# Transposes by DMA in the first block, and another order of work in the last

## The diff under test

- Tiles 4 to 7 and the keys of block 0 are transposed by DMA from SyncE's queue, as in the later blocks. Their TensorE transposes and the copies out of PSUM are gone. SyncE no longer waits for the first gate weights before this; the loads of `fgbc` and of tiles 8 and on follow the transposes.
- At the start, the first forget gate alone is done in halves around the transposes of tile 3; the engines' orders are adapted.
- In every block the first token tile's output projection does seven of its eight products in both halves before it waits for the last mixed row.
- In the last block the gates GZB 3 and GZA 0 go to the banks `ob` and `sx`, the masks come ahead of `final(4 * j - 1)`, the state update of the last tile, which nothing reads, is left out, and some norms change places.

```diff
         def xn_home(t):
-            return xn[t % 2][:] if t < 8 or t % 4 < 2 else em[t % 2][:].bitcast(BF16)
+            if t < 4 or t % 4 < 2:
+                return xn[t % 2][:]
+            return ((rso, rsc) if t < 8 else em)[t % 2][:].bitcast(BF16)
...
+        def z_ring(j, g, sub):
+            if j == NB - 1 and (g, sub) in ((GZB, 3), (GZA, 0)):
+                return ob if g == GZB else sx
+            return ps
...
         def hT_ready(t):
-            if t < 8:
-                return (v_hT if t % 2 else a_hT), t // 2 + 1
-            return d_hT[t % 4], 16 * (t // 4 - 1)
+            if t < 4:
+                return ((v_hT, 1), (v_hT, 2), (a_hT, 1), (v_hT, 3))[t]
+            return d_hT[t % 4], 16 * (t // 4)
...
             load_x(0)
             sp.dma_start(out=gbc[:], in_=ng_d).then_inc(d_gbc, 16)
-            sp.wait_ge(d_w[GU], 16)
+            for t in range(4, 8):
+                transpose_x(t)
+            for h in range(4):
+                transpose_k(0, h)
             sp.dma_start(out=fgbc[:], in_=fg_d).then_inc(d_fgbc, 16)
...
+            def first_outproj(j):
+                order = z_order(j)
+                halves = []
+                for hf in range(2):
+                    bank, prev = ps.put(("out", 4 * j, hf))
+                    if prev:
+                        pe.wait_ge(*read(prev))
+                    if j == 0 and hf == 0:
+                        pe.wait_ge(d_wo, 16)
+                    for n in range(7):
+                        if hf == 0:
+                            pe.wait_ge(v_mix, 8 * j + n + 1)
+                        pe.matmul(bank[:], mixT[:, order[n], 0:128], wout[:, order[n], hf * 512:(hf + 1) * 512],
+                                  start=(n == 0), stop=False)
+                    halves.append(bank)
+                pe.wait_ge(v_mix, 8 * j + 8)
+                for hf in range(2):
+                    pe.matmul(halves[hf][:], mixT[:, order[7], 0:128], wout[:, order[7], hf * 512:(hf + 1) * 512],
+                              start=False, stop=True).then_inc(ps.full, 1)
...
             pe.wait_ge(d_cb, 16)
-            for t in range(4):
+            for t in range(3):
                 transposes(t)
+            first_forget(0)
+            transposes(3)
+            first_forget(1)
+            for h in range(1, 4):
+                inproj(0, GF, h)
             for h in range(4):
-                forget_half(h, 0)
-                forget_half(h, 1)
-            first_values(0)
-            transposes(4)
-            first_values(1)
-            first_values(2)
-            transposes(5)
-            first_values(3)
-            inproj(0, GQ, 0)
-            transposes(6)
-            inproj(0, GQ, 1)
-            transposes(7)
-            inproj(0, GQ, 2)
-            inproj(0, GQ, 3)
+                first_values(h)
+            for h in range(4):
+                inproj(0, GQ, h)
             for j in range(NB - 1):
                 for i in range(4):
-                    if j == 0:
-                        k_tokens(j, i)
                     inproj(j + 1, GF, i)
...
             inproj(j, GGB, 3)
+            sum_c(j, 2)
             sum_o(j, 2)
-            update(j, 3)
-            sum_c(j, 2)
             inproj(j, GZB, 0)
...
-            final(4 * j - 1)
-            gate_y(j, 0)
             mask_scores(j, 0)
             mask_scores(j, 1)
+            gate_y(j, 0)
             gate_u(j, 1)
             mask_scores(j, 2)
             update(j, 0)
             mask_scores(j, 3)
+            final(4 * j - 1)
```

More of the change, by code:

```diff
@@ L146, in build_nc @@
             sem("a_tanh"), sem("a_v"), sem("a_ln"), sem("a_en"), sem("a_dec"), sem("a_ep"))
-        a_kt, a_R, a_u, a_z, a_ssq2 = sem("a_kt"), sem("a_R"), sem("a_u"), sem("a_z"), sem("a_ssq2")
+        a_R, a_u, a_z, a_ssq2 = sem("a_R"), sem("a_u"), sem("a_z"), sem("a_ssq2")
         a_osq, a_oln, a_ors = sem("a_osq"), sem("a_oln"), sem("a_ors")
@@ L157, in build_nc @@
         v_mix, v_add, v_fin = sem("v_mix"), sem("v_add"), sem("v_fin")
-        v_v = sem("v_v")
         p_halo = sem("p_halo")
@@ L210, in read @@
                 return hT_ready(4 * j + i)
[L211 to L214, removed]
+            return {GF: a_tanh, GV: a_v, GQ: v_q, GU: a_u, GGC: v_cu, GGB: v_y, "sc": v_scm, "o": v_on,
+                    "so": a_ors, "sc2": a_crs}[kind], n
         def sp_program(sp):
@@ L242, in transpose_x @@
                 sp.wait_ge(v_xn, t + 1)
-                if t % 4 == 0:
+                if t >= 8 and t % 4 == 0:
                     sp.wait_ge(ps.full, ps.get((GZB, t // 4 - 2, 3))[1])
@@ L249, in transpose_k @@
             def transpose_k(j, h):
-                if h == 0:
+                if j and h == 0:
                     sp.wait_ge(sx.full, sx.get(("u", j - 1, 3))[1])
@@ L291, in transposes, with first_forget @@
                 ins.then_inc(ring.full, 1)
-            def forget_half(sub, hf):
+            def first_forget(hf):
                 if hf == 0:
-                    bank, prev = ps.put((GF, 0, sub))
-                    pe.wait_ge(d_wp[sub], 16)
-                else:
[L299 to L302, removed]
+                    bank, prev = ps.put((GF, 0, 0))
+                    pe.wait_ge(d_wp[0], 16)
+                else:
+                    bank, _ = ps.get((GF, 0, 0))
+                for t in (2 * hf, 2 * hf + 1):
+                    pe.wait_ge(*hT_ready(t))
                 ts = slice(hf * 256, hf * 256 + 256)
                 for k in range(8):
-                    ins = pe.matmul(bank[:, ts], wp[:, sub, k, :], hT[0][:, k, ts],
-                                    start=(k == 0), stop=(k == 7))
+                    ins = pe.matmul(bank[:, ts], wp[:, 0, k, :], hT[0][:, k, ts], start=(k == 0), stop=(k == 7))
                 if hf:
@@ L310, in inproj @@
             def inproj(j, g, sub):
-                bank, prev = ps.put((g, j, sub))
+                ring = z_ring(j, g, sub)
+                bank, prev = ring.put((g, j, sub))
                 if prev:
                     pe.wait_ge(*read(prev))
-                if j == 0 and g == GQ:
-                    pe.wait_ge(d_wp[8 + sub], 16)
+                if j == 0 and g in (GF, GQ):
+                    pe.wait_ge(d_wp[4 * WP.index(g) + sub], 16)
                 elif j == 0 and sub == 0:
@@ L318, in inproj @@
                 if g == GF and sub == 0:
-                    for t in range(4 * j + (2 if j == 1 else 0), 4 * j + 4):
+                    for t in range(4 * j, 4 * j + 4):
                         pe.wait_ge(*hT_ready(t))
@@ L327, in inproj @@
                                     start=(k == 0), stop=(k == 7))
-                ins.then_inc(ps.full, 1)
+                ins.then_inc(ring.full, 1)
             def first_values(h):
@@ L350, in v_tile @@
                 ins.then_inc(ps.full, 1)
[L352 to L361, removed]
             def scores(j, i):
@@ L379, in update @@
                 if i == 0:
-                    pe.wait_ge(a_v, 4 * j + 2)
-                if i == 0 and j == 0:
-                    pe.wait_ge(v_v, 2)
-                if j == 0:
-                    pe.wait_ge(a_kt, i + 1)
-                elif i == 0:
+                    pe.wait_ge(a_v, 4 * j + 4)
                     for h in range(4):
-                        pe.wait_ge(d_kt[h], 16 * j)
+                        pe.wait_ge(d_kt[h], 16 * j + 16)
                 for h in range(4):
@@ L428, in outproj @@
                     pe.wait_ge(*read(prev))
-                if j == 0 and i == 0 and hf == 0:
-                    pe.wait_ge(d_wo, 16)
                 for n, k in enumerate(z_order(j)):
-                    if i == 0 and hf == 0:
-                        pe.wait_ge(v_mix, 8 * j + n + 1)
                     ins = pe.matmul(bank[:], mixT[:, k, i * 128:(i + 1) * 128],
@@ L436, in outproj @@
                 ins.then_inc(ps.full, 1)
+            def first_outproj(j):
[17 more added lines that the diff above has]
+                              start=False, stop=True).then_inc(ps.full, 1)
             pe.wait_ge(d_cb, 16)
-            for t in range(4):
+            for t in range(3):
                 transposes(t)
-            for h in range(4):
-                forget_half(h, 0)
-                forget_half(h, 1)
-            first_values(0)
-            transposes(4)
-            first_values(1)
-            first_values(2)
-            transposes(5)
-            first_values(3)
-            inproj(0, GQ, 0)
-            transposes(6)
-            inproj(0, GQ, 1)
-            transposes(7)
-            inproj(0, GQ, 2)
-            inproj(0, GQ, 3)
+            first_forget(0)
[3 more added lines that the diff above has]
+                inproj(0, GF, h)
+            for h in range(4):
+                first_values(h)
+            for h in range(4):
+                inproj(0, GQ, h)
             for j in range(NB - 1):
                 for i in range(4):
-                    if j == 0:
-                        k_tokens(j, i)
```

(96 more changed lines are left out.)

## What the kernel has to compute

```
h    = rmsnorm(x, norm_gain)
q, f_logit, v, z_a, u, gate_b, gate_c, z_b = split(h @ w_in, 8)      # 512 columns each
f    = lb + (1 - lb) * sigmoid(f_logit);  k = 1 - f
S_t  = diag(f_t) S_{t-1} + k_t v_t^T;     o_t = S_t^T q_t             # chunkwise, 4 heads of 128
o_a  = grouped_rmsnorm(o) * silu(z_a)
o_b  = grouped_rmsnorm(gate_b * conv3(gate_c * u)) * silu(z_b)
out  = rmsnorm(x + concat(o_a, o_b) @ w_out, final_norm_gain)
```

## Baseline

| | |
|---|---|
| time, median of 3 runs | 353.69 us (353.58 to 355.38) |
| profiled execution: time | 353.54 us |
| profiled execution: span of the slowest core | 352.0 us |
| TensorE (PE) busy | 310.4 us, 88% |
| VectorE (DVE) busy | 240.9 us, 68% |
| ScalarE (ACT) busy | 214.8 us, 61% |
| DMA, over the span | 40.85 MB, mean 116 GB/s |
| chain that ended last | PE 62%, ACT 12%, issue 10%, DVE 10%, DMA 3% |

### One profiled run, no edit

One profiled execution on the slowest core, in us unless ns is written; L12 is line 12 of the kernel. 1 busy time (PEld: TensorE's weight loads), 2 busy tenths in 40 slices (PEclk: granted clock), 3 DMA queues, 4 the chain that ended last, 5 costly groups with the idle time before them and its releaser, 6 DMA issues.

```text
span 352.0 us, 6324 instructions; the slowest of 8 cores (350.2 to 352.0 us)
## 1 busy us (share of the span) xinstructions
PE 310.4 (88%) x1772; PEld 155.8 (44%) x1772; DVE 240.9 (68%) x410; ACT 214.8 (61%) x416; POOL 41.7 (12%) x94
## 2 busy tenths in 40 slices
PE   0399769998999999997999999997999998996992
PEld 0278434553444444543444444543444444542440
DVE  3435880888997474888987465888756568885455
ACT  3658746887686227869675237857664243696463
POOL 8331300001211010001220010000000121000000
PEclk9999999999999999999999999999999999999997
DMA  6999999998262845100253832000503143200114
GB/s 170 225 235 230 166 193 195 191 181 142 66 175 92 162 167 194 47 1 1 103 137 122 180 138 104 0 3 1 119 2 119 62 179 133 109 1 0 61 61 179
DMA packets 25233, 40.85 MB, mean 116 GB/s; under 512 B 16240, under 2 KB 16368, under 8 KB 24432
## 3 DMA queue, kind: packets, MB, share of 16 engines
q1 hardware_dynamic: 21312, 26.22, 24.1%
q0 software_dynamic: 3744, 14.22, 21.7%
q10 hardware_dynamic: 144, 0.02, 0.0%
HBM read 38.94 MB, written 8.39 MB: 134 GB/s over the span
## 4 chain that ended last, share of the span: by engine, by line
PE 62%; ACT 12%; issue 10%; DVE 10%; DMA 3%; DVEq 1%; POOL 1%; ACTq 0%; POOLq 0%
PE ps L326 35%; PE ps L434 14%; PE ps L347 6%; DMA on<-x 3%; PE ps L305 3%; DVE bb L882 2%; ACT sx L676 1%; DVE yb L976 1%; ACT Rbf L661 1%; ACT sa L716 1%; ACT sa L556 1%; ACT em L647 1%; ACT L716 1%; ACT rso L680 1%; DVE kinv L904 1%
## 5 line engine op out<-in xcount | busy, mean ns | idle before, releaser
L326 PE MATMUL ps<-hT,wg 128*128 128x512 bf16 x640 | 145.8, 379 | 3.9 <-ACT sa L716 3.8
L326 PEld LDWEIGHTS ps<-hT,wg 128*128 128x128 bf16 x640 | 61.3, 98 | 74.1 <-issue 5.9
L434 PE MATMUL ps<-wout,mixT 128*128 128x512 bf16 x256 | 56.5, 379 | 1.6 <-DVE mixT L1004 1.6
L326 PE MATMUL ps<-hT,wp 128*128 128x512 bf16 x224 | 51.3, 379 | 1.4 <-DVE yb L987 1.4
L434 PEld LDWEIGHTS ps<-wout,mixT 128*128 128x128 bf16 x256 | 25.0, 98 | 32.5 <-issue 3.4
L326 PEld LDWEIGHTS ps<-hT,wp 128*128 128x128 bf16 x224 | 21.3, 97 | 25.5 <-issue 1.9
L716 ACT ACTIVATE sa<-ps 128x512 f32<-128x512 f32 x32 | 18.7, 597 | 17.4 <-PE ps L326 13.9
L347 PE MATMUL ps<-wp,hT 128*128 128x512 bf16 x96 | 22.7, 379 | 0.0
L918 DVE CAST_PREDICATED scm<-cb_sb,sx 128x512 bf16<-128x512 uint16 x16 | 10.9, 685 | 15.7 <-PE sx L371 15.7
L1014 DVE TENSOR_TENSOR on<-ps,on 128x512 f32<-128x512 f32 x16 | 11.1, 691 | 14.9 <-PE ps L434 14.9
L617 ACT ACTIVATE tt<-ps 128x512 f32<-128x512 f32 x16 | 9.6, 599 | 18.7 <-PE ps L326 13.1
(11 more groups left out here) (140 smaller groups left out, 472.6 us busy)
## 6 DMA issues: line engine op xcount, KB each, us to landing
wg<-w_g POOLq DMA_DIRECT2D x5, 1024.0 KB, 41.8
xa<-x SPq DMA_DIRECT2D x9, 512.0 KB, 4.9
bb<-x SPq DMA_DIRECT2D x8, 512.0 KB, 4.2
on<-x SPq DMA_DIRECT2D x8, 512.0 KB, 4.3
out<-on SPq DMA_DIRECT2D x8, 512.0 KB, 2.7
out<-bb SPq DMA_DIRECT2D x7, 512.0 KB, 2.9
wp<-w_p POOLq DMA_DIRECT2D x12, 256.0 KB, 19.0
wout<-w_out POOLq DMA_DIRECT2D x1, 2048.0 KB, 67.8
```

Source lines behind the costliest of these rows:

```text
L326: ins = pe.matmul(bank[:], w, hT[j % 2][:, k, :], start=(k == 0), stop=(k == 7))
L434: ins = pe.matmul(bank[:], mixT[:, k, i * 128:(i + 1) * 128], wout[:, k, hf * 512:(hf + 1) * 512], start=(n == 0), stop=(n == 7))
```

## Forecast, written ahead of the run

The prediction took TensorE as the bound, busy nearly everywhere from 52 us, so its standstills move the end. It summed 353.7 + 20.5 - 1.5 - 4 to about 368 us and predicted 367 us, range 345 to 382.

## On the chip

Change in run time: +10.0%.

The changed kernel takes 389.87 us against 353.89 us (medians of four runs each), 36.0 us more; the ratio is 1.0997, 95% interval 1.0960 to 1.1033.

What follows compares the result with a forecast made beforehand.

Steps and rivals of the forecast that it cites:

- The transposes share the engines with the weights, and the forget gate waits for them: Start: token tiles 4 to 7 transpose on full DMA engines, so block 1's forget gate starts some 20 us later.
- At one eighth of the engines four transposes last about 42 us: Start: 1.3 us or more of all engines each; begun near 30 us, the four transposes end near 72 us.
- up to the end of the weight stream: Start: the transposes' many small packets, 4334 against 669, may make the delay worse, lasting until the weights have landed.
- the term: Start: the late forget gate of block 1 adds 20.5 us to the kernel's time.
- the prediction's other terms: Gains set against the late forget gate: 1.5 us from key transposes, about 4 us from last block and split output product.
- Sixteen key transposes off TensorE's path, 1.5 us: Block 0: its sixteen key transposes leave TensorE's path, saving about 1.5 us.
- About 4 us from the last block and the split output product: Two gates through idle banks remove most of a 2.92 us wait; masks, dropped update, split product perhaps 1 us more.
- The way to the other side, transposes slipping through quickly for 345 us: Start: all four tiles land before 48 us, gaining 4 to 5 us besides the end's 4; chance of faster 0.31.

## Afterwards

### Why the prediction was right in direction and too small by 23 us

The main cause of the loss is that the DMA transposes of token tiles 4 to 7 were put into the stretch in which the weight stream fills all sixteen DMA engines. TensorE stood still for 43.9 us waiting for the last of them and took up the next block's forget gate at 93.29 us instead of 51.46. The two queues went forward packet for packet, so the many small packets of the transposes could not all pass before the weights ran out at 90.8 us. With the later weights held back until the transposes had landed, and only GpSimd's order altered for it, that wait was 1.7 us and the kernel took 352.9 us instead of 389.9; with the start put back as it was and the rest of the change kept it took 345.0 us.

- **The transposes share the engines with the weights, and the forget gate waits for them: right.** The prediction read this from the slow loads on the hardware queue in that stretch (12.8 us for one of 512 KB), and it held.
- **"At one eighth of the engines four transposes last about 42 us": the step that failed.** The prediction took 12.5%, the share of the engines' time that the hardware queue had from 40 to 62 us before, as the share that the transposes would get, and let them end near 72 us; tiles 5 to 7 landed at 91.4, 92.2 and 93.2 us. The eighth was measured on packets of large loads, 219 packets in 22 us, and in a stretch whose first 6 us had no such packets; where they ran, from 50 to 65 us, they had 21 to 25% of the time, and 89, 95 and 83 packets beside 89, 92 and 87 of the weights in each 5 us. What the queues share is turns and not time. Transpose packets are small, and in the same 22 us 493 of them passed, with only 8.4% of the engines' time. Four tiles have some 4200 packets, so at such a pace they could not end before the weights did. What ended them was the end of the weight stream: the last weights landed at 90.8 us, and in the 11 us from 86 us on 4585 packets of tokens and keys passed. Holding back only the last 2 MB of weights moved the forget gate from 93.29 to 80.27 us and the time to 375.1 us, which a fixed share would not have done. The prediction named this case ("up to the end of the weight stream") and did not put it into its sum or its range. By it the term would have been 88 - 51.5 = 36.5 us, from the landing of the last weights before (88.1 us), and the sum about 385 us by the prediction's other terms.
- **Sixteen key transposes off TensorE's path, 1.5 us: right, but covered by the clock.** From the start of the forget gate to block 0's first scores the kernel before took 8.4 us, and the changed kernel with the weights held back 6.9 us: 1.5 us less, 0.7 us of it a wait for a copy of the keys that is gone too. In the changed kernel itself the same stretch took 9.3 us, so the lag grew from 41.8 to 42.7 us. The granted clock is the reason: it had fallen to half, 1.2 GHz, by 47.5 us, in the last query gate and behind waits of 2.7 and 2.9 us for weights, was still there when the forget gate began, and was back at full, 2.4 GHz, from 99 us. The 32 forget products took 9.48 us; with the weights held back the same 32 took 7.07 us at the full clock, so that is 2.4 us more. Windows of core 7 after (engine busy times and counts, granted clock, DMA share, GB/s):

```profile
46.00:86.00 40.00, 3.02 (x8) 0.91 (x8) 0.98 (x2) 0.00 (x0) 0.00 (x0) 0.51 1.13 163
86.00:93.00 7.00, 0.00 (x0) 0.00 (x0) 0.00 (x0) 0.00 (x0) 0.00 (x0) 0.50 1.32 129
93.00:103.00 10.00, 9.71 (x37) 4.04 (x38) 0.00 (x0) 3.16 (x5) 0.00 (x0) 0.74 0.68 150
103.00:120.00 17.00, 17.00 (x99) 8.47 (x98) 13.38 (x27) 15.40 (x32) 0.00 (x0) 1.00 0.07 29
```

- **About 4 us from the last block and the split output product: half of what came.** From block 0's first scores to the end the changed kernel gained 8.4 us, and with the start put back the kernel measured 8.9 us less than before. The last block from its first scores gave 3.5 us of the 8.4, close to the 4; the other 4.9 us came from the blocks before it, where the prediction counted almost nothing. Over the whole kernel the waits for the SiLU gates fell from 3.8 to 0.2 us, those for the convolution's squares from 3.9 to 1.3 us and those for the mixed rows from 1.6 us to none; which of the moved orders gave how much was not separated.
- **The way to the other side, transposes slipping through quickly for 345 us: did not happen** with the weights in flight. With them held back the start did gain (block 0's first scores at 50.4 to 53.8 us on the eight cores, against 56.8 to 59.2 us with the start put back), but it was lost again to 11.2 us of waiting for the late gate weights.

The Trainium skill, in "DMA: Bandwidth & Descriptors", section "Queues, rings and completion order", says that each DMA engine takes turns between the queues that have work, one packet at a time. The traces agree wherever both queues were full: 493 transpose packets beside 497 weight packets in 40 to 62 us, and before the change 95 load packets beside 92 in 55 to 60 us. Longer windows depart from it only where one of the two queues was empty or running out: before the change 219 beside 448, with no loads in the first 6 of the 22 us, and with the last 2 MB of weights held back 1023 beside 498, with 693 of the 1023 in the 9 us in which the weights ran out. Whether the profile's packet is the same thing as the packet of the Trainium skill is not shown.

### What to carry to other kernels

Here a DMA transpose of one token tile landed after 3.2 us on idle DMA engines, and after 42 to 64 us where it was issued among the weights: its cost was set by what the other queue had in flight. Before moving work onto a queue, read the view of that very stretch, and only where the queue has work; count the packets and not only the time or bytes, divide the packets to be moved by the pace at which the two queues go forward, and if that ends behind the competing stream, take the end of that stream as the likely end. A bundle whose total is 10% slower can hold a part that is 2.5% faster: compare the two traces landmark by landmark, and time the parts apart.

### What was not expected of the hardware

The engine that issues was held up too: the instruction that issues one DMA transpose of a token tile took 1.2 to 1.3 us on SyncE with idle DMA engines and 22.7 and 37.4 us beside the weights, so all that stood behind it in SyncE's program (tile 7, the keys, the next loads) was late as well, though its data was ready. And the transposes hardly slowed the weights: the software queue moved 497 packets in 40 to 62 us with them, 448 before with plain loads beside it, and its last transfer landed at 90.8 us instead of 88.1 us.
